# A mixture-of-experts layer: which engine empties the down projections and the gathered columns

### What does this kernel compute?

```python
D_MODEL, D_EXPERT, N_EXPERTS, TOPK_IN_GROUP = 2048, 512, 16, 2
h = rms_norm(x, g_mix); proj = h @ w_in           # sliding-window + MoBA attention, gated
...
x = x + merged @ w_out
h = rms_norm(x, g_ffn)                            # hierarchical MoE: top-1 group, top-2 experts in it
hid = jax.nn.silu(jnp.einsum('td,edf->tef', t, w_gate_e)) * jnp.einsum('td,edf->tef', t, w_up_e)
out = jnp.einsum('tef,efd->td', hid * combine[:, :, None].astype(hid.dtype), w_down_e)
x = x + out
```

### Which lines change?

ScalarE evicts both banks of every down block (four activations with a per-row scale in place of two); VectorE's two of each block go, and with them the semaphore Y_dve. Of the 16 gathers for four experts, VectorE evicts five (k = 1, 4, 7, 10, 13) and ScalarE eleven; before it was eight each. Waits on Y_dve become waits on Y_act, which is raised after all four activations.

```diff
 def routed_plan():
-            bank_free[b] = [("X_act" if k % 2 == 0 else "X_dve", 8 * G + k // 2 + 1)]
+            bank_free[b] = [("X_dve", 5 * G + k // 3 + 1) if k % 3 == 1 else ("X_act", 11 * G + k - (k + 1) // 3 + 1)]
...
             put("down", x=x, n=c, bank=b, free=free, slice=i, loaded=slice_loaded(i), combined=combined.get(c, 0))
-            bank_free[b] = [("Y_act", 4 * x + c + 1), ("Y_dve", 4 * x + c + 1)]
+            bank_free[b] = [("Y_act", 4 * x + c + 1)]
...
 tensor_routed, combine:
-                w.wait_ge(sem["Y_act"] if tg < 2 else sem["Y_dve"], 4 * x + n + 1)
+                w.wait_ge(sem["Y_act"], 4 * x + n + 1)
...
 def scalar_routed(e, w, part):
-            if kind == "gather" and s["k"] % 2 == 0:
+            if kind == "gather" and s["k"] % 3 != 1:
...
-                for par in range(2):
-                    r = e.activation(out=Y[ed * 64:ed * 64 + 64, par, n * 512:(n + 1) * 512], in_=PS(b)[par * 64:par * 64 + 64, :],
-                                     func=AF.Copy, scale=wcur[par * 64:par * 64 + 64, e4, 0:1])
+                for tg in range(4):
+                    par = tg % 2
+                    r = e.activation(out=Y[ed * 64:ed * 64 + 64, tg, n * 512:(n + 1) * 512], in_=PS(b + tg // 2)[par * 64:par * 64 + 64, :],
+                                     func=AF.Copy, scale=wcur[par * 64:par * 64 + 64, e4, tg // 2:tg // 2 + 1])
                 r.then_inc(sem["Y_act"], 1)
...
 def vector_routed(e, w, part, done=None):
-            elif kind == "gather" and s["k"] % 2 == 1:
+            elif kind == "gather" and s["k"] % 3 == 1:
...
-            elif kind == "down":
-                x, n, b = s["x"], s["n"], s["bank"]
-                e4, ed, wcur = x % 4, x % 2, wsl[(x // 4) % 2]
-                w.wait_ge(sem["slice_used"], s["slice"] + 1)
-                w.wait_ge(sem["slot_w"], x // 4 + 1)
-                w.wait_ge(sem["combine_mm"], s["combined"])
-                for par in range(2):
-                    r = e.tensor_scalar(out=Y[ed * 64:ed * 64 + 64, 2 + par, n * 512:(n + 1) * 512], in0=PS(b + 1)[par * 64:par * 64 + 64, :],
-                                        scalar1=wcur[par * 64:par * 64 + 64, e4, 1:2], scalar2=None, op0=ALU.mult)
-                r.then_inc(sem["Y_dve"], 1)
```

More of the change, by code:

```diff
@@ L950, in build_program @@
     signals("onehot", "gather_mm", "X_act", "X_dve", "slot_w_mm", "slot_w", "onehot_turn", "O_act", "O_dve", "slice_used", "silu", "hid",
-            "Y_act", "Y_dve", "combine_mm", "y_add")
+            "Y_act", "combine_mm", "y_add")
     signals("h2_all_turn", "h2_all", "dense_gate_mm", "dense_silu", "dense_hid", "dense_mm", "dense_add")
@@ L1225, in tensor_routed @@
                     w.wait_ge(sem["silu"] if u == 0 else sem["hid"], 2 * (x - 1) + fp + 1)
-                    w.wait_ge(sem["X_act"], 8 * (x // 4 + 1))
-                    w.wait_ge(sem["X_dve"], 8 * (x // 4 + 1))
+                    w.wait_ge(sem["X_act"], 11 * (x // 4 + 1))
+                    w.wait_ge(sem["X_dve"], 5 * (x // 4 + 1))
                 Wv = ring[i % NR].rearrange("p (k f) -> p k f", f=128)
@@ L1775, in vector_dense @@
     def vector_dense(e, w):
-        w.wait_ge(sem["X_act"], 8)
+        w.wait_ge(sem["X_act"], 11)
         for t in range(8):
```

### What does the profiler show before the change?

How to read it: one execution, slowest core, us unless ns; L and a number is a source line. 1 busy time by engine, 2 the same in 40 slices (tenths; PEclk the granted TensorE clock), 3 DMA queues, 4 the chain that set the end, 5 groups by cost and what they waited for, 6 DMA issues and landing times.

```text
span 1797.0 us, 29705 instructions; the slowest of 8 cores (1781.1 to 1797.0 us)
## 1 busy us (share of the span) xinstructions
PE 1573.8 (88%) x11198; PEld 1026.1 (57%) x11198; DVE 769.3 (43%) x1203; ACT 685.7 (38%) x1156; POOL 143.3 (8%) x282
## 2 busy tenths in 40 slices
PE   1777888989989999899999999999579898988995
PEld 1443455556656665544444446888466666666761
DVE  2755445433333333221221222244517665864675
ACT  3765656555655565811111110133212332313221
POOL 0010201102002100011111100001010010000100
PEclk9988988999999999899999999999899999999998
DMA  9549997997997999747787735333489799797995
GB/s 238 192 89 117 118 113 100 118 117 109 107 123 108 119 106 127 176 108 130 126 140 129 117 70 174 115 117 117 85 180 247 180 217 253 169 229 182 222 251 206
DMA packets 57649, 266.96 MB, mean 149 GB/s; under 512 B 10656, under 2 KB 10912, under 8 KB 49376
## 3 DMA queue, kind: packets, MB, share of 16 engines
q0 software_dynamic: 27168, 152.06, 59.3%
q1 hardware_dynamic: 30336, 112.92, 18.9%
HBM read 408.61 MB, written 73.40 MB: 268 GB/s over the span
## 4 chain that ended last, share of the span: by engine, by line
PE 71%; DVE 10%; DMA 6%; issue 5%; ACT 5%; SPq 1%; DVEq 0%; ACTq 0%
PE psum L999 13%; PE psum L1126 12%; PE psum L1230 6%; PE psum L1146 6%; PE psum L1132 6%; DMA arena<-wbf 6%; PE psum L1011 6%; PE psum L1243 5%; DVE arena L1771 3%; PE psum L1106 3%; PE psum L1079 3%; DVE arena L1731 2%; PE psum L1195 2%; PE psum L1166 2%; ACT arena L1330 1%
## 5 line engine op out<-in xcount | busy, mean ns | idle before, releaser
L999 PE MATMUL psum<-arena 128*128 128x512 bf16 x1072 | 278.4, 399 | 1.9 <-DVE arena L1525 1.2
L1230 PE MATMUL psum<-arena 128*128 128x224 bf16 x2048 | 218.9, 260 | 15.9 <-DMA arena<-wbf 12.0
L1126 PE MATMUL psum<-arena 128*128 128x512 bf16 x1024 | 226.2, 379 | 0.0
L1230 PEld LDWEIGHTS psum<-arena 128*128 128x128 bf16 x2048 | 196.9, 98 | 48.0 <-issue 20.4
L1370 ACT ACTIVATE arena<-psum 128x512 bf16<-128x512 f32 x320 | 174.3, 572 | 74.8 <-PE psum L1079 61.1
L999 PEld LDWEIGHTS psum<-arena 128*128 128x128 bf16 x1072 | 105.2, 102 | 113.2 <-issue 31.4
L1126 PEld LDWEIGHTS psum<-arena 128*128 128x128 bf16 x1024 | 100.2, 98 | 120.6
L1525 DVE SCALAR_TENSOR_TENSOR arena<-psum,arena 64x512 bf16<-64x512 f32 (+1 forms) x121 | 90.6, 749 | 149.3 <-ACT arena L1339 148.5
L1771 DVE TENSOR_TENSOR arena<-psum,arena 128x1024 f32<-128x1024 f32 x128 | 150.3, 1220 | 3.9 <-PE psum L1255 3.5
L1243 PE MATMUL psum<-arena 128*128 128x512 bf16 x512 | 123.6, 392 | 19.4 <-DVE arena L1753 6.3
L1454 ACT ACTIVATE arena<-psum,arena 64x512 bf16<-64x512 f32 x128 | 87.4, 683 | 125.5 <-PE psum L1243 124.7
(11 more groups left out here) (165 smaller groups left out, 1801.2 us busy)
## 6 DMA issues: line engine op xcount, KB each, us to landing
wbf<-wexp POOLq DMA_DIRECT2D x108, 512.0 KB, 45.8
arena<-wbf SPq DMA_DIRECT2D x108, 512.0 KB, 13.6
arena<-wexp POOLq DMA_DIRECT2D x84, 512.0 KB, 10.9
arena<-win POOLq DMA_DIRECT2D x58, 512.0 KB, 11.5
arena<-xs SPq DMA_DIRECT2D x24, 1024.0 KB, 8.1
arena<-wobf SPq DMA_DIRECT2D x18, 1024.0 KB, 5.1
wobf<-wo POOLq DMA_DIRECT2D x8, 1024.0 KB, 64.6
arena<-wup POOLq DMA_DIRECT2D x16, 512.0 KB, 12.8
```

The costliest lines, as they stand in the source:

```text
L999: r = e.matmul(PS(s["bank"], 0, s["width"]), lhsT=wslot[slot][:, k, :], rhs=rhs, start=(k == 0), stop=(k == 15))
L1126: r = e.matmul(PS(bank), lhsT=wt[:, k, :], rhs=hTo[:, k, tl:tl + 512], start=(k == 0), stop=(k == 15))
L1230: r = e.matmul(PS(bank, f * 256, f * 256 + 4 * CAP), lhsT=Wv[:, k, :], rhs=X[:, k, e4 * 4 * CAP:(e4 + 1) * 4 * CAP], start=(k == 0), stop= ...
```

### How fast was the old version?

| what | before |
|---|---|
| profiled execution, its span | 1798.72 us, 1797.0 us |
| spans of the eight cores | 1781.1 to 1797.0 us |
| TensorE busy (matmul) | 1573.8 us, 88% |
| VectorE busy | 769.3 us, 43% |
| ScalarE busy | 685.7 us, 38% |
| mean granted TensorE clock of the slowest core | 0.965 |

### What did the forecast say?

It took TensorE to set the pace where the change acts, with ScalarE's evictions now holding it up. Terms 35 + 9 + 2 - 3 - 7 gave +36 us, so 1837 us, 8 in 10 between 1815 and 1855.

### Faster or slower?

The kernel now needs 1.8% more time.

The changed kernel takes 1834.0 us (median of four runs, 1830.5 to 1835.9) beside 1802.4 us for the kernel before (median of four, 1797.9 to 1847.5; the 1805.8 us put down earlier is that of the first three). The ratio is 1.0176, 95% interval 1.0155 to 1.0198: some 32 us slower. Measured a second time it was 1.0180 (1.0164 to 1.0196).

A forecast was written before the change was run, and what follows sets the result against it.

The forecast's parts named there:

- The main cause: Down blocks: four 0.683 us activations put 2.74 us per block on ScalarE against 1.83 us of TensorE matmuls.
- One phase, an expert's four down blocks: Down projection: block 2 starts at 5.1 us, block 3 at 7.8, TensorE leaves at 9.65, 2.3 us late.
- Fifteen times that phase: Down projections of fifteen experts, each 2.3 us late: 35 us slower.
- The combine behind odd experts: After odd experts the second combine finds its bank pair taken until 13.3 us: 1.35 us, seven times, 9 us.
- The gathers: At the gathers, where TensorE waits 10.7 us, perhaps 3 us is gained.
- The last expert: Final expert's down blocks and additions: each block waits longer for its eviction, plus 2 us.
- The waits for weights: Before gate/up, TensorE's 7.5 us wait mostly vanishes because a slower TensorE asks later: 7 us back.
- The rival: Weight stream paces the slowest core; new stalls only replace weight waits: 1803 us, not slower; no separate chance given.
- the lighter VectorE: VectorE, losing 1.5 us per down block, shortens waits before products and combines; part of the not-slower case, 1803 us.
- The chances: Whole kernel: faster by over 2% 0.04, within 2% 0.41, slower by over 2% 0.55.

### Why was the prediction right?

The prediction was 1837 us, by its sum 36 us slower; measured were 1834.0 us and 32 us. The main cause is the one it named: ScalarE alone needs about 2.74 us to empty a down block that TensorE makes in 1.83 us, and with only two pairs of banks TensorE waits for it, 33.5 us at the down blocks and 18.7 us at the combines behind them.

- **The cause is shown.** With the down evictions alone moved to ScalarE the kernel took 1837.6 us beside 1796.1 us (ratio 1.0223); with the gathers alone moved it was 3.6 us faster (0.998). With one eviction in four left to VectorE, 2.06 us of ScalarE per block, the ratio was 1.0022. It is a rate that is exceeded, not a price per wait.
- **It isn't the way the banks are handed over.** With a signal after each bank TensorE waited 14.8 us for ScalarE at the down blocks in place of 29.0 us (both from 1370 us on), but the combines behind waited 24.1 in place of 17.2 us, and the ratio stayed at 1.0173. ScalarE still needed 11.2 us for an expert's four blocks, in which TensorE has 7.3 us of matmuls. A gain of some 5 us isn't excluded by the intervals.
- **One phase, an expert's four down blocks, was worked out rightly step by step.** Counted from its first matmul, predicted were block 2 at 5.1, block 3 at 7.8 and TensorE's leaving at 9.65 us; the trace shows 5.06, 7.86 and 9.58 us. That is 2.24 us late against the 7.34 us of the same phase before.
- **Fifteen times that phase was too much.** The prediction put 35 us. The fifteen phases grew from 122.2 to 150.3 us, by 28.1 us (to 153.2, by 31.0 us, with the down evictions alone moved). Nine were 2.2 to 2.35 us late, as worked out. The other six were 0.6 to 2.0 us late, because they had been longer before: for example, 1.63 us in one had gone on a wait for ScalarE, and two ran at a granted clock of 0.81 where the phase worked out had 1.00. The 33.5 us of waits for ScalarE took the place of some of that time.
- **The combine behind odd experts was right.** Predicted were 1.35 us, seven times; one of them waited 1.43 us, and the combines' 18.7 us for ScalarE less the last expert's 8.6 leave 10.1 us, 1.4 us each.
- **The gathers were right.** Predicted were 3 us back; alone they gave 3.6 us.
- **The last expert was mis-sized.** The prediction gave it 2 us. With only this expert's evictions moved the ratio was 1.003, 5.4 us. It had worked out no block there, only that each waits longer. The four waits show the term: 1.28, 2.20, 2.57 and 2.58 us in place of three of 1.13, 0.95 and 1.34.
- **The waits for weights were mis-sized the other way.** The prediction gave back 7 us, from the trace after 1370 us only; from 1330 us on TensorE's wait for weights at gate and up went from 12.0 to 0.4 us.
- **The rival fell.** It was that the weight stream sets the pace and would swallow the new stalls. It swallowed about 12 us, nearly all the wait for weights at gate and up that there was. Nor did the lighter VectorE help much: from 1370 us on, TensorE's waits at the down blocks for its products went from 5.7 to 7.0 us, those at the combines for its additions from 5.2 to 3.3 us.

So the mechanism was right and the nearness of the sum in part luck. Between the two profiled executions the fifteen phases grew by 28.1 us where 35 were predicted. The stretches between them shrank by 0.3 us where 9 - 3 - 7 = -1 us were. The last expert's stretch grew by 5.5 us where 2 were. That makes 33.3 of the 34.5 us between the two spans: 7 us too much in the first term made up for 3.5 us too little in the last.

The chances fitted less well than the time. More than half, 0.55, went to a loss of over 2%; the ratio of 1.0176, with its interval up to 1.0198, lies just under that, where the prediction had put 0.41.

The Trainium skill, "Perfetto Trace Analysis", section "Optimization Strategy", says that the same gap repeating on an engine that should be saturated can mean that there isn't enough SBUF or PSUM for the next tile. The gap does repeat here, 1.40 and 0.91 us in one expert's four down blocks. But what shrank it was a faster emptying (three evictions of four on ScalarE), while freeing half a pair earlier moved the wait to the combines. No run here had a third pair of banks, so what more PSUM would give isn't shown. Still, read the gap's length against the evicting engine's rate first.

The Trainium skill, "ScalarE: Activation LUTs", section "What ACT_TABLE_LOAD costs", gives about 280 + 0.833 N ns for an activation over 128 rows with one pointer operand (in its case the bias) and says that back-to-back ones overlap by about 93 ns. The activations here have 64 rows and a pointer for the scale. For 512 columns that would be 707 ns, and 614 ns apart: an estimate from that page of 2.46 us per block. The trace shows 683 ns for one and 11.16 us for 16, so 698 ns apart. No overlap is seen, and the measured rate is the one that the loss follows.

### What carries over to other kernels?

When an engine takes over evictions, compare its time per block with TensorE's time per block in that stage, not its busy share of the span: after the change ScalarE was 43% busy and still too slow where it mattered. With two pairs of banks, draw one phase block by block, and the stretch behind it too, because an emptying engine that lags is met again by the next user of the banks. If only part of the work fits, or nearly fits, under TensorE's time, move that part: here three evictions of four cost 4 us where four of four cost 32 us, each with the moved gathers' gain in it.

### What did the runs show of the hardware that was not expected?

- Sixteen activations in a row took 11.16 us where one takes 683 ns: they come about 15 ns further apart than one lasts, with nothing overlapped.
- In the last expert's stretch the mean granted TensorE clock was lower after the change. The stretch before, then the same stretch after (start and end, length, busy us of TensorE's matmuls, its weight loads, VectorE, ScalarE and GpSimd, granted clock, DMA share, GB/s):

```profile
1756.14:1788.72 32.58, 21.10 (x66) 5.70 (x64) 25.25 (x26) 5.46 (x8) 0.00 (x0) 0.84 0.46 171
```

```profile
1785.49:1823.62 38.13, 24.07 (x66) 6.17 (x63) 19.81 (x18) 10.91 (x16) 0.00 (x0) 0.69 0.41 152
```

  The clock fell from 0.84 to 0.69 of full speed as a mean of the two levels, 2.4 and 1.2 GHz, with TensorE idle for 14 of 38 us (before, 11 of 33 us). VectorE worked 5.4 us less there and the stretch still became 5.5 us longer. Over the whole span the clock hardly moved (0.965 and 0.964).
